# Head norm inside the delta rule, a pipelined outer projection, and a selection threshold built from bits

## What was changed

The head norm of two chunks (8+p and 7-p, the first that both chains have finished) is done in each step from the tenth on, with the squares on GpSimd and the inverse root as Ln and Exp on ScalarE; `pe_outnorm`, `act_outnorm` and `dve_outnorm` go. `w_out` is loaded in the last step. In the outer projection, the second norm and the router run one and two chunks behind the matmuls; the roots there are Ln and Exp too. The selection lays the probabilities out as 128 rows of 256 (8 rows for each expert) and builds the threshold in 15 rounds of two bits: three candidates, three counts, one matmul that sums the counts over the 8 rows, and a choice. Tokens above the threshold and tokens equal to it are then placed in two passes. Unit 18 is no longer copied; six units instead of eight are copied in the delta rule, and four instead of three in the outer projection.

```diff
-TKV_SEL = 4 + 2 * (CAP // 8) - 1 + 2
-TKV_POS = TKV_SEL + 3
-
-PRE = sorted([6, 18] + list(range(3, 2 * E, 2)))
+TKV_SEL = 2 + 3 * 15 + 2
+TKV_POS = TKV_SEL + 5
+
+PRE = sorted([6] + list(range(3, 2 * E, 2)))
 
 PRE_QKV = [0, 3, 6]
 PRE_Z = [3, 4]
-PRE_DELTA = [1, 3, 5, 7, 9, 11, 13, 15]
-PRE_OUT = [3, 8, 13]
+PRE_DELTA = [1, 3, 5, 7, 9, 11]
+PRE_OUT = [1, 5, 9, 13]
...
+            for p in (6, 7):
+                act_head_rt(e, p)
+                act_head(e, p)
+
+        def act_head_rt(e, p):
+
+            e.wait_ge(S["on_v"], 6 * p + 2)
+            e.activation(out=HRS, in_=HSS, func=AF.Ln, bias=epsc[:, :], scale=1.0 / 128).then_inc(S["on_rt"], 1)
+            e.wait_ge(S["on_rt"], 2 * p + 1)
+            e.activation(out=HRS, in_=HRS, func=AF.Exp, scale=-0.5).then_inc(S["on_rt"], 1)
+
+        def act_head(e, p):
+            for i, c in enumerate(CX):
+                n = 8 + p if i == 0 else 7 - p
+                e.wait_ge(S["on_tr"], 2 * p + 1 + i)
+                e.wait_ge(S["ds_p0"], 2 * p + 18)
+                e.wait_ge(S["ds_p1"], 2 * p + 18)
+                e.activation(out=OT[:, :, n * 128:(n + 1) * 128], in_=pb16(c.b3)[:, 0:512].rearrange("p (a b) -> p a b", b=128), func=AF.Copy).then_inc(S["on_cp"], 1)
...
+        def dve_head_sum(e, p, i):
+            e.wait_ge(S["on_sq"], 2 * p + 1 + i)
+            if p > 0:
+                e.wait_ge(S["on_rt"], 2 * p)
+            e.tensor_reduce(out=HSS[:, 4 * i:4 * i + 4], in_=TMPO[:, :, :], axis=AX.X, op=ALU.add).then_inc(S["on_v"], 1)
+
+        def dve_head(e, p):
+            e.wait_ge(S["on_rt"], 2 * p + 2)
+            for i, n in enumerate((8 + p, 7 - p)):
+                e.tensor_tensor(out=OACC[:, n, :, :], in0=OACC[:, n, :, :], in1=HRS[:, 4 * i:4 * i + 4].unsqueeze(2).to_broadcast([128, 4, 128]), op=ALU.mult).then_inc(S["on_v"], 1)
+            if p > 0:
+                e.wait_ge(S["on_tr"], 2 * p)
+            for i, n in enumerate((8 + p, 7 - p)):
+                e.wait_ge(S["on_v"], 6 * p + 3 + i)
+                e.tensor_tensor(out=OGB[i][:, :], in0=OACC[:, n, :, :].rearrange("p h d -> p (h d)"), in1=ZS[:, n, :], op=ALU.mult).then_inc(S["on_v"], 1)
...
+        def pool_head(e, p):
+
+            e.wait_ge(S["do_acc0"], 5 * (p + 9))
+            e.wait_ge(S["do_acc1"], 5 * (p + 9))
+            for i, n in enumerate((8 + p, 7 - p)):
+                if p > 0 or i > 0:
+                    e.wait_ge(S["on_v"], 6 * p + 1 if i else 6 * p - 4)
+                e.tensor_tensor(out=TMPO[:, :, :], in0=OACC[:, n, :, :], in1=OACC[:, n, :, :], op=ALU.mult).then_inc(S["on_sq"], 1)
...
+        def pe_head(e, p):
+
+            for i, c in enumerate(CX):
+                e.wait_ge(S["on_v"], 6 * p + 5 + i)
+                e.wait_ge(S["do_acc" + c.d], 5 * min(NTC, p + 10))
+                if p == 7:
+                    e.wait_ge(S["on_cp"], 14)
+                for h in range(4):
+                    op = e.transpose(pb16(c.b3)[:, h * 128:(h + 1) * 128], OGB[i][:, h * 128:(h + 1) * 128], identb[:, :])
+                op.then_inc(S["on_tr"], 1)
...
+                if t >= 10:
+                    dve_head_sum(e, t - 10, 0)
...
+                if t == NTC - 1:
+
+                    e.wait_ge(S["du_kq0"], 32)
+                    e.wait_ge(S["du_kq1"], 32)
+                    e.dma_start(out=WOUT[:, :, :], in_=wout_d.rearrange("(c p) n -> p c n", p=128)).then_inc(S["wo_in"], 16)
+            pool_head(e, 7)
...
-            e.wait_ge(S["ds_p0"], 32)
-            e.wait_ge(S["ds_p1"], 32)
-            e.wait_ge(S["du_kq0"], 32)
-            e.wait_ge(S["du_kq1"], 32)
-            e.dma_start(out=WOUT[:, :, :], in_=wout_d.rearrange("(c p) n -> p c n", p=128)).then_inc(S["wo_in"], 16)
             j0 = PRE_Z[-1] + 1 + len(PRE_DELTA)
             pool_pre(e, j0)
 
@@ -1412,14 +1488,14 @@
             e.wait_ge(S["ds_y0"], 16)
             e.wait_ge(S["ds_y1"], 16)
             load_gu(e, 0)
-            e.wait_ge(S["on_v"], 80)
+            e.wait_ge(S["on_v"], 48)
...
-            for tc in range(-1, NTC + 1):
-                t1 = tc + 1
-                if t1 < NTC:
-                    ts_ = slice(t1 * 128, (t1 + 1) * 128)
-                    e.wait_ge(S["on_cp"], 16)
+            e.wait_ge(S["du_rv0"], 112)
+            e.wait_ge(S["du_pt0"], 160)
+            for tc in range(NTC + 2):
+                if tc < NTC:
+                    ts_ = slice(tc * 128, (tc + 1) * 128)
+                    if tc == 0:
+                        e.wait_ge(S["on_cp"], 16)
                     for half in range(2):
-                        pb = 2 * (t1 % 2) + half
-                        if t1 >= 2:
-                            e.wait_ge(S["op_h"], 2 * (t1 - 2) + half + 1)
+                        pb = 2 * (tc % 2) + half
+                        if tc >= 2:
+                            e.wait_ge(S["op_h"], 2 * (tc - 2) + half + 1)
                         for cc in range(8):
                             lh = OT[:, cc, ts_] if cc < 4 else OPT[:, cc - 4, ts_]
                             op = e.matmul(pf(pb), lh, WOUT[:, cc, half * 512:(half + 1) * 512], start=(cc == 0), stop=(cc == 7))
                         op.then_inc(S["op_mm"], 1)
-                if 0 <= tc < NTC:
-                    e.wait_ge(S["n2_v"], 2 * tc + 2)
-                    if tc >= 1:
-                        e.wait_ge(S["n2_cp"], 2 * tc)
+                if tc >= 2:
...
+            e.wait_ge(S["tk_pt"], 1)
+            for half in range(2):
+                op = e.transpose(pf(0)[:, half * 128:(half + 1) * 128], PT2[:, half * 128:(half + 1) * 128], ident[:, :])
             op.then_inc(S["tk_tr"], 1)
+            for r in range(NRND):
+
+                e.wait_ge(S["tk_c"], 3 * r + 3)
+                e.matmul(pf(1)[:, 0:3], blk8[:, :], CNT[:, 0:3], start=True, stop=True).then_inc(S["tk_n"], 1)
             e.wait_ge(S["tk_v"], TKV_SEL)
-            for tc in range(NTC):
-                op = e.transpose(SV[:, tc, :], SELT[0:16, tc * 128:(tc + 1) * 128], ident[0:16, 0:16])
+            for half in range(2):
+                for m in range(2):
+                    op = e.transpose(pb16(4)[:, (half * 2 + m) * 128:(half * 2 + m + 1) * 128], GE[m][:, half * 128:(half + 1) * 128], identb[:, :])
             op.then_inc(S["tk_st"], 1)
-            e.wait_ge(S["tk_v"], TKV_SEL + 1)
-            for tc in range(NTC):
-                mms = [(onesb, t2) for t2 in range(tc)] + [(ltb, tc)]
-                for i_, (lh, t2) in enumerate(mms):
-                    op = e.matmul(PV[:, tc, :], lh[:, :], selb[:, t2, :], start=(i_ == 0), stop=(i_ == len(mms) - 1))
+
+            e.wait_ge(S["tk_sc"], 2)
+            e.matmul(pf(5)[:, :], ltb[:, :], SELB, start=True, stop=False)
+            for t2 in range(NTC - 1):
+                e.matmul(pf(5)[:, (t2 + 1) * 32:512].rearrange("p (t m) -> p t m", m=32), onesb[:, :], selb[:, t2, :].unsqueeze(1).to_broadcast([128, 15 - t2, 32]), start=False, stop=(t2 == NTC - 2))
+            for t2 in range(NTC):
+                op = e.matmul(NSEL, onesb[:, :], selb[:, t2, :], start=(t2 == 0), stop=(t2 == NTC - 1))
             op.then_inc(S["tk_pv"], 1)
...
+            for r in range(NRND):
+                n = 2 + 3 * r
+                e.wait_ge(S["tk_v"], n)
+                if r > 0:
+                    e.wait_ge(S["tk_c"], 3 * r)
+                e.tensor_tensor(out=CAND.bitcast(I32), in0=kc[:, 3 * r:3 * r + 3].bitcast(I32), in1=MC[r % 2][:, 3:4].bitcast(I32).to_broadcast([128, 3]), op=ALU.bitwise_or).then_inc(S["tk_v"], 1)
+                e.wait_ge(S["tk_v"], n + 1)
+                if r > 0:
+                    e.wait_ge(S["tk_n"], r)
+                for j in range(3):
+                    junk = SELB[:, j * 256:(j + 1) * 256] if j < 2 else GE[0]
+                    e.tensor_scalar(out=junk, in0=P8[:, :], scalar1=CAND[:, j:j + 1], scalar2=None, op0=ALU.is_ge, op1=ALU.add, accum_out=CNT[:, j:j + 1]).then_inc(S["tk_c"], 1)
+                e.wait_ge(S["tk_n"], r + 1)
+                e.scalar_tensor_tensor(out=MC[r % 2][:, 0:3], in0=pf(1)[:, 0:3], scalar=CAP - 0.5, in1=CAND, op0=ALU.is_ge, op1=ALU.mult).then_inc(S["tk_v"], 1)
+                e.wait_ge(S["tk_v"], n + 2)
+                e.tensor_reduce(out=MC[(r + 1) % 2][:, 3:4], in_=MC[r % 2], axis=AX.X, op=ALU.max).then_inc(S["tk_v"], 1)
+            n = 2 + 3 * NRND
+            e.wait_ge(S["tk_v"], n)
+            for m, op in enumerate((ALU.is_gt, ALU.is_equal)):
+                e.tensor_scalar(out=GE[m], in0=P8[:, :], scalar1=MC[NRND % 2][:, 3:4], scalar2=None, op0=op).then_inc(S["tk_v"], 1)
+            assert n + 2 == TKV_SEL
...
-            for rnd in range(CAP // 8):
-                e.wait_ge(S["tk_v"], n)
-                e.max(out=M8[0:16, :], in_=WORK[0:16, :]).then_inc(S["tk_v"], 1)
-                n += 1
-                if rnd < CAP // 8 - 1:
-                    e.wait_ge(S["tk_v"], n)
```

(151 more changed lines are left out.)

120 lines of the change are left out of this document (39 added, 81 removed).

## What the kernel has to compute

```
def _hybrid_mixer(xn, ...):                  # T = 2048, 4 delta heads of 128, 4 pool groups of 128
    q, k, v, z, ab, u = ...                  # x @ w_in, short convolution, silu
    o = o_fwd + o_bwd                        # gated delta rule forwards and backwards, per head
    o = _rmsnorm(o, head_norm_w) * silu(z)   # the head norm
    return concat([o.reshape(B, T, 512), o_pool], -1) @ w_out

def _expert_choice_ffn(xn, router_w, w_gate, w_up, w_down):   # D 1024, 16 experts, FF 2048, f32 weights
    cap = EC_CAPACITY * T // N_EXPERTS       # 256 tokens for each expert
    probs = softmax(xn @ router_w)
    gate, idx = lax.top_k(swapaxes(probs, 1, 2), cap)          # each expert chooses its tokens
    xg = xn[bidx, idx]
    h = silu(xg @ w_gate) * (xg @ w_up)
    y = (h @ w_down) * gate[..., None]
    return zeros_like(xn).at[bidx, idx].add(y)

h = h + _hybrid_mixer(_rmsnorm(h, norm_mix_w), ...)
h = h + _expert_choice_ffn(_rmsnorm(h, norm_ffn_w), ...)
return _rmsnorm(h, norm_final_w)
```

## Baseline

| | us |
|---|---|
| time before, median of 3 runs | 2613.16 (2602.14 to 2619.24) |
| the profiled execution, time | 2605.58 |
| its span (slowest of the 8 cores) | 2602.3 (cores 2556.4 to 2602.3) |
| PE busy | 1616.5 (62%) |
| DVE busy | 953.6 (37%) |
| ACT busy | 696.5 (27%) |
| POOL busy | 471.7 (18%) |
| software DMA queue | 340.96 MB, 78.3% of 16 engines |
| HBM read, written | 560.75 MB, 144.70 MB |

### Its profile

The page is one execution under the profiler, slowest core; times in us unless marked ns, Lnnn a source line. Parts: engine busy times, 40 slices in busy tenths (PEclk is TensorE's granted clock), DMA queues, the critical chain, the costliest instruction groups (busy, mean ns, idle before and its releaser), DMA issues.

```text
span 2602.3 us, 43945 instructions; the slowest of 8 cores (2556.4 to 2602.3 us)
## 1 busy us (share of the span) xinstructions
PE 1616.5 (62%) x17028; PEld 1163.1 (45%) x17028; DVE 953.6 (37%) x1731; ACT 696.5 (27%) x1255; POOL 471.7 (18%) x455
## 2 busy tenths in 40 slices
PE   1444347387777787536871019987777777777760
PEld 1211123176666666414541017765555555555540
DVE  3456253354444444562228972211111111111113
ACT  4445243143334334313440002111111111111113
POOL 1022000153343344211110001111111111111000
PEclk9867668698888889757665559998888888888885
DMA  8668429716777766899999995999999999999957
GB/s 175 93 65 99 62 28 110 90 21 86 94 99 99 98 79 86 116 121 206 206 179 110 106 148 149 253 227 217 212 216 217 277 217 214 214 212 216 214 144 257
DMA packets 135337, 392.48 MB, mean 151 GB/s; under 512 B 5728, under 2 KB 12640, under 8 KB 130784
## 3 DMA queue, kind: packets, MB, share of 16 engines
q0 software_dynamic: 118288, 340.96, 78.3%
q1 hardware_dynamic: 16848, 48.73, 6.0%
HBM read 560.75 MB, written 144.70 MB: 271 GB/s over the span
## 4 chain that ended last, share of the span: by engine, by line
PE 50%; DVE 14%; DMA 12%; another core or an unknown queue 9%; issue 8%; ACT 6%; POOL 1%; SPq 0%; DVEq 0%; ACTq 0%; POOLq 0%
PE ps L687 13%; PE ps L667 7%; DMA h_rows<-arena,idx 5%; PE ps L328 5%; PE ps L526 3%; PE ps L511 3%; PE ps L601 3%; PE ps L510 3%; DVE arena L1177 3%; DVE arena L1181 3%; DMA arena<-w_in 3%; DMA arena<-x 2%; PE ps L619 2%; PE ps L482 1%
## 5 line engine op out<-in xcount | busy, mean ns | idle before, releaser
L687 PE MATMUL ps<-arena 128*128 128x256 bf16 x4096 | 534.7, 289 | 210.2 <-DVE arena L1238 163.9
L687 PEld LDWEIGHTS ps<-arena 128*128 128x128 bf16 x4096 | 419.4, 103 | 325.6 <-issue 221.9
L1238 DVE TENSOR_TENSOR arena<-arena,ps 128x256 bf16<-128x256 f32 x256 | 107.4, 420 | 508.3 <-ACT arena L918 508.3
L667 PE MATMUL ps<-arena 128*128 128x512 bf16 x1024 | 263.3, 385 | 0.0
L918 ACT ACTIVATE arena<-ps 128x256 f32<-128x256 f32 x256 | 97.1, 385 | 497.2 <-PE ps L687 497.2
L511 PE MATMUL ps<-arena 64*64 64x64 f32 x2560 | 173.3, 230 | 30.9 <-issue 30.9
L511 PEld LDWEIGHTS ps<-arena 64*64 64x64 f32 x2560 | 154.5, 146 | 30.0 <-issue 29.9
L510 PE MATMUL ps<-arena 64*64 64x64 f32 x2048 | 154.0, 238 | 22.3 <-issue 13.7
L328 PE MATMUL ps<-arena 128*128 128x512 bf16 x512 | 139.5, 441 | 43.9 <-DMA arena<-w_in 43.9
L510 PEld LDWEIGHTS ps<-arena 64*64 64x64 f32 x2048 | 135.2, 146 | 49.1 <-issue 45.4
L526 PE MATMUL ps<-arena 64*64 64x64 f32 x2560 | 121.8, 233 | 32.6 <-issue 28.5
(11 more groups left out here) (229 smaller groups left out, 2475.8 us busy)
## 6 DMA issues: line engine op xcount, KB each, us to landing
arena<-pre_gu POOLq DMA_DIRECT2D x17, 4096.0 KB, 58.5
pre_gu<-wg POOLq DMA_DIRECT2D x17, 2048.0 KB, 26.2
pre_gu<-wu POOLq DMA_DIRECT2D x17, 2048.0 KB, 48.0
pre_dn<-wd POOLq DMA_DIRECT2D x17, 2048.0 KB, 59.9
arena<-pre_dn POOLq DMA_DIRECT2D x17, 2048.0 KB, 58.3
arena<-wg POOLq DMA_DIRECT2D x15, 2048.0 KB, 58.2
arena<-wu POOLq DMA_DIRECT2D x15, 2048.0 KB, 70.7
arena<-wd POOLq DMA_DIRECT2D x15, 2048.0 KB, 82.0
```

Of the source, the lines that this page charges most:

```text
L667: op = e.matmul(pf(jc * 2 + half), HTT[:, fc, jc * 128:(jc + 1) * 128], WDN[u % 3][:, fc % 8, half * 512:(half + 1) * 512], start=(fc == 0 ...
L687: op = e.matmul(pf(hb)[:, gu * 256:(gu + 1) * 256], WGU[u % 3][:, gu, dc, (fc % 8) * 128:(fc % 8 + 1) * 128], XG[e_ % 2][:, dc, :], start= ...
L1238: e.tensor_tensor(out=HTT[:, fc, :], in0=SGs[fc % 2][:, :], in1=pf(4 + fc % 2)[:, 256:512], op=ALU.mult).then_inc(S["e_ht"], 1)
```

## Forecast, written ahead of the run

DMA traffic behind the delta rule, not the relieved engines, was taken as the bound; 54 - 10 + 5 + 19 - 25 = 43 us on 2613 gave 2656, shaded to 2648 us, range 2560 to 2695.

## Measured

Run time went up by 1.7%.

The change made the kernel slower: 2640.41 us (median of 21 runs, 2612.41 to 2674.39) against 2597.09 us for the kernel before in the same runs (2572.44 to 2629.64); ratio 1.017, 95% interval 1.0135 to 1.0204. The profiled execution took 2620.07 us, with a span of 2618.5 us on its slowest core (2547.4 to 2618.5).

The account below looks back on a forecast made before the run.

Parts of the forecast that it names:

- The gain of the engines: Ahead of the experts: with head norm hidden and projection pipelined, engines could reach the experts some 150 us earlier.
- the first step: Behind the delta rule: DMA traffic, not the relieved engines, bounds the kernel; engines reaching the experts find their weights missing.
- the search for the threshold: In the selection: fifteen rounds with three VectorE passes, a small matmul and three small steps, estimated at 42 us.
- A copy costs 54 us: Selection stretch: 17.9 MB moved in 154 us at 116 GB/s, so one copied unit costs 54 us of full DMA.
- One copy more means 54 us more: Behind the delta rule: five units copied instead of four, expert loads wait for all of them, +54 us.
- The 10 and 25 us of the prediction: Before the experts: about -10 us for w_out loaded early; perhaps -25 us because the first expert's lists stand ready.
- The head norm inside the delta rule costs 5 us: In the delta rule: the head work placed there adds +5 us.
- Copies moved out of the delta rule only cost: Delta rule copies six units instead of eight, its last steps leave DMA idle; one more copy follows, +54 us.
- Unit 18, no longer copied, costs the experts 19 us: In the experts: the two around unit 18 take 111.9 us against 2 x 65.4; its direct load gives back 19 us.
- 25 us return with the first experts: At the first experts: perhaps 25 us return, since the first expert's lists stand ready while the last weights land.
- +5, +19 and +19: Head work in the delta rule +5; behind it 54 - 10 - 25 = +19; unit 18's direct load in the experts +19.
- its 43: Whole kernel: the sum 54 - 10 + 5 + 19 - 25 = 43 us, added to 2613 us.

## Afterwards

### Why the prediction was right, and where its sum was wrong

The prediction, 2648 us with a range of 2560 to 2695, held: 2640.41 us, 1.017 times the 2597.09 us of the kernel before measured beside it; 1.013 had been forecast.

**The main cause.** The change takes the engines to the lists of the first expert 215 us sooner (254 instead of 470 us behind the last step of the delta rule, means of eight cores), and all of it becomes one wait: 219.5 us of TensorE on the gather of the first rows, with the DMA busy 1.00 of that time. The first expert starts 487 us behind the delta rule, before 482, because the DMA has the same 73.1 MB to move in that stretch as before (means of eight cores). What fills the DMA there are weight units that are copied as bf16 for later loads. Without the four copies in the outer projection, whose units were then loaded directly, the first expert came after 269 us and the kernel took 0.962 of the time before. With the same transfers issued in another order, the copies behind the first gather, the first expert came after 270 us, but TensorE then stood 183.7 us for unit 3, and the ratio was 1.027. So it is the amount that has to pass before unit 3, not the order of the transfers; a load of unit 3 that does not wait for all copies was not tried.

**The gain of the engines was there.** That the gain would be hidden by transfers was the first step, and it was right: without the four copies in the outer projection the new engine work ran at 0.962 of the time before and the old at 1.021. The prediction put the gain at 150 us and the search for the threshold at 42 us; they measured 215 and 40 us.

**A copy costs 54 us: right.** The prediction read it from the bytes of one stretch (116 GB/s over 154 us). Taking four copies away moved the first expert by 217.8 us, 54 us each; since the engines set its start then, that is the least that they cost. The profile counts a copied block by its 2048 KB of bf16; it is read as f32, twice as wide, so the plateau of 109 GB/s in the copies is about 327 GB/s of HBM traffic per core, an estimate. The Trainium skill's HBM Reference (Specifications (TRN2)) gives about 358 GB/s per core with both cores of a pair streaming; the estimate from the trace comes near that.

**One copy more means 54 us more: wrong.** This is the step that failed. The prediction counted five copies behind the delta rule where four had been, +54 us, less 10 us for `w_out`. It counted where copies are issued, and not what is still in the queue when the delta rule ends. In bytes nothing was added: 73.1 MB passed between the end of the delta rule and the first expert before, and 73.1 MB after. Before, these were four copies, `w_out` (2.1 MB) and, as the difference, some 4.2 MB of copies left over from the late steps of the delta rule (on core 4 the last one was issued 15 us before the end of the delta rule); after, they are five copies, with `w_out` already loaded and nothing left over. So the stretch measured 487 us, +5 against before, where 54 - 10 - 25 = +19 was put down. The old engine work and the old transfers ended nearly together: with the copies of the outer projection taken away the kernel before still needed 477 us, and with the old copy lists the fast engine work still needed 481 us. The 10 and 25 us of the prediction are read from no row.

**The head norm inside the delta rule costs 5 us: wrong, about 30.** The last five step lengths of core 4 took 180.7 us in the kernel after and 149.2 us in the kernel before with only the copy lists changed (means of eight cores: 178.1 and 144.8 us). The 5 us are read from no row. The work itself is not the cost. GpSimd does two squares through one buffer; the second waits for VectorE to sum the first (50.7 us in 160), and behind it in GpSimd's program stands an addition of the delta rule that TensorE needs (13.7 us of direct wait). With the squares moved behind that addition the five steps took 148.3 us, and the ratio was 1.009 (0.9988 to 1.0189). How much of the 30 us comes out at the end is open: the ratios say some 21 us, and the two intervals touch.

**Copies moved out of the delta rule only cost: incomplete.** They also gave something back. The same five step lengths took 165.6 us (891.8 to 1057.4) in the kernel before, with copies up to step 15, against 149.2 with the change's lists, whose last copy is in step 11. So the lists took some 16 us from the delta rule, and the head norm's 31 us came out as a net +15 (means of eight cores: 164.2, 144.8 and 178.1 us, a net +14).

**Unit 18, no longer copied, costs the experts 19 us: right.** The experts around it, 8 to 10, took 197.5 us against 179.0, +18.5. All experts together took 967 us against 957; why the others were some 8 us shorter was not looked for. In the kernel before with the change's lists they took 978 us, and each further unit loaded directly cost 21 us.

**25 us return with the first experts: not seen.** Experts 0 to 3 took 185.3 us against 187.0 before.

The pieces read from the profiles (means of eight cores) are +14 in the last steps of the delta rule, +5 behind it and +10 in the experts: 29 us, where the prediction had +5, +19 and +19, which make its 43. The medians are 43 us apart, so that the prediction's sum met them is in part luck; the other 14 us are not assigned. A profile is one execution: the first ten step lengths of the delta rule, alike in all the kernels, took 331 to 355 us in the eight profiled executions, 351 before and 331 after, which is why the whole delta rule shows 515 and 509 us there, while two other kernels with the delta rule of the kernel after took 527 and 526 us. That the parts of the change do not add (lists alone 1.026, engine work with the old lists 1.022, both 1.017) is not explained beyond this; the intervals overlap.

### What to carry to other kernels

Before a shorter engine stage is worth anything, ask what the transfers behind it need: a queue at a share of 1.0 for the whole stage is a floor (with the old lists 481 us, whether the engines were ready after 298 us or, as before, only after 470), and transfers that once filled an engine's time have to be priced again. Count the bytes that pass in the stretch, with what an earlier stage leaves in the queue, and not the transfers issued in it. Here one copy cost 54 us in front of the experts and gave 21 us back in them, which paid only while an old selection of some 150 us had to be waited for anyway. Work put "inside" another stage is not free because its engine has idle time: see which instructions of that other stage now stand behind its waits in the same engine's program.

### What the runs showed of the hardware that was not expected

A small gather issued behind large transfers of the same queue landed 219.5 us later, and in 3.64 us without the four copies ahead of it. The Trainium skill's DMA: Bandwidth & Descriptors (Two DMAs through the same engine are not ordered) says that descriptors of one queue of one DMA engine start in order; the gather's late landing agrees with that.

A step of the delta rule with a copy is longer: in the kernel before with the change's lists the 15 step lengths (means of eight cores) are 26.7, 44.5, 27.5, 38.0, 29.5, 39.5, 27.4, 38.1, 29.1, 38.8, 27.0, 38.6, 27.6, 26.6 and 23.8 us, long every second time, as the copies go, and short once they stop. With the old lists, which have a copy in step 13, the last length but one is 37.0 us instead of 26.6. Why such a step takes 10 us more was not looked for.
